# Building the one-hot rows of the expert gates eight tokens at a time

### What is the reference?

```python
eidx = i1 * N_KEYS + i2                      # (T, 128): the chosen experts
gates = jax.nn.softmax(sc, axis=-1)          # (T, 128): their gates
act = gelu(einsum('cd,ced->ce', x, u_emb[eidx]))
out = einsum('ce,ced->cd', gates * act, v_emb[eidx])
```

### What was edited?

`hot1` and `hot2` become one tile each, of 16 tokens in two runs of eight. VectorE makes `hot1` for a run with one comparison of 128 x 1024, without the gate; ScalarE then multiplies each token's 128 columns by the gate in place, eight instructions a run. `hot2` of a run is made either by GpSimd (eight instructions, as before) or by VectorE (one comparison): GpSimd has all runs of the first 128 tokens and every second run of the last 128.

```diff
             def make_hots(t):
-                on_pool = not (b == 1 and t % 2)
-                hots[t] = [self.event("hot1"), self.event("hot2_g" if on_pool else "hot2_v")]
-                self.add(Hots(t, on_pool, hot_free[t % N_HOT], hots[t][0], hots[t][1], copied))
+                r = t // HOT_RUN
+                on_pool = b == 0 or r % 2 == 0
+                eq, two = self.event("hot_eq"), self.event("hot2_g" if on_pool else "hot2_v")
+                one = self.event("hot1")
+                hots[r] = [one, two]
+                self.add(Hots(t, on_pool, hot_free[r % len(hot_free)], eq, one, two, copied))
...
+def keys_and_choices(M, which, p):
+
+    shape = [P, HOT_RUN, N_KEYS]
+    return (M.row("iota").unsqueeze(1).broadcast_to(shape),
+            M.by_choice[:, which, p.t:p.t + HOT_RUN].unsqueeze(2).broadcast_to(shape))
...
 # ScalarE
+    def hots(p):
+        for k in range(HOT_RUN):
+            one = M.hot1[:, (p.t + k) % N_HOT, :]
+            a.own()
+            a.wait_ge(*p.eq)
+            e.activation(one, one, ACT.Copy, scale=M.by_choice[:, 2, p.t + k:p.t + k + 1]
+                         ).then_inc(a.sem("hot1" if k == HOT_RUN - 1 else None), 1)
...
 # VectorE
-        e.tensor_scalar(M.hot1[h][:], iota, M.by_choice[:, 0, p.t:p.t + 1], M.by_choice[:, 2, p.t:p.t + 1],
-                        ALU.is_equal, ALU.mult).then_inc(v.sem("hot1"), 1)
+        e.tensor_tensor(M.hot1[:, run_of(p), :], *keys_and_choices(M, 0, p), ALU.is_equal).then_inc(v.sem("hot_eq"), 1)
         if not p.on_pool:
             v.own()
-            e.tensor_scalar(M.hot2[h][:], iota, M.by_choice[:, 1, p.t:p.t + 1], None,
+            e.tensor_tensor(M.hot2[:, run_of(p), :], *keys_and_choices(M, 1, p),
                             ALU.is_equal).then_inc(v.sem("hot2_v"), 1)
...
 # GpSimd
-        if p.on_pool:
-            h = p.t % N_HOT
+        for t in range(p.t, p.t + HOT_RUN) if p.on_pool else ():
```

More of the change, by code:

```diff
@@ L46 @@
 NEG = -1e30
-N_RAW, N_SPLIT, N_HOT = 2, 3, 16
+N_RAW, N_SPLIT, N_HOT, HOT_RUN = 2, 3, 16, 8
 COLS = [("conv_w", 4 * LT), ("conv_b", LT), ("fwd_ba", LT), ("fwd_bx", LT), ("fwd_lam", LT),
@@ L145, in __init__ @@
         self.by_choice = at("by_choice", o + 16 * KB, [P, 3, S])
-        self.hot1 = [at(f"hot1_{i}", o + 512 * i, [P, N_KEYS]) for i in range(N_HOT)]
-        self.hot2 = [at(f"hot2_{i}", scr + 16 * KB + 512 * i, [P, N_KEYS]) for i in range(N_HOT)]
+        self.hot1 = at("hot1", o, [P, N_HOT, N_KEYS])
+        self.hot2 = at("hot2", scr + 16 * KB, [P, N_HOT, N_KEYS])
         self.stage = [at(f"g_stage{i}", scr + 8 * KB * i, [P, PARTS, PT, PT]) for i in range(2)]
@@ L241 @@
 TurnChoices = namedtuple("TurnChoices", "b bank free picked turned copied after")
-Hots = namedtuple("Hots", "t on_pool free one two turned")
+Hots = namedtuple("Hots", "t on_pool free eq one two turned")
 HotProduct = namedtuple("HotProduct", "t4 bank free ready done staged stage_free")
@@ L287 @@
     "act": ("hi main_a flip_hi lru_gate lru_tanh lru_exp lru_sqrt soft_exp pt_a k_twice sq ss soft_a lru_square rec_a "
-            "ylru_hi pq_copied pick_exp choices_copied staged gate_hi renewed sigmoid z_hi hid_hi"),
+            "ylru_hi pq_copied pick_exp choices_copied hot1 staged gate_hi renewed sigmoid z_hi hid_hi"),
     "dve": ("lo main_v flip_lo mean xn roped lru_half lru_done biased necked pt_v out_rows soft_v ylru lru_mean "
-            "ylru_lo att_rows routed best pick_begun picked hot1 hot2_v gated gate_lo x_final kr qr z_sum z_lo hid_lo"),
+            "ylru_lo att_rows routed best pick_begun picked hot_eq hot2_v gated gate_lo x_final kr qr z_sum z_lo hid_lo"),
     "pool": "rooted lru_input hot2_g",
@@ L763, in experts @@
         stage_free = [in_columns, in_columns]
-        hot_free = [xn_rows + all_scored for _ in range(N_HOT)]
+        hot_free = [xn_rows + all_scored for _ in range(N_HOT // HOT_RUN)]
         def pick_choices(b):
@@ L794, in make_hots @@
             def make_hots(t):
-                on_pool = not (b == 1 and t % 2)
-                hots[t] = [self.event("hot1"), self.event("hot2_g" if on_pool else "hot2_v")]
-                self.add(Hots(t, on_pool, hot_free[t % N_HOT], hots[t][0], hots[t][1], copied))
+                r = t // HOT_RUN
[4 more added lines that the diff above has]
+                self.add(Hots(t, on_pool, hot_free[r % len(hot_free)], eq, one, two, copied))
+                hot_free[r % len(hot_free)] = []
             def product(t4):
@@ L802, in product @@
                 done, staged = self.event("hot_done"), self.event("staged")
-                self.add(HotProduct(t4, bank, free, hots[t4 + 2] + hots[t4 + 3], done, staged, stage_free[s]))
+                self.add(HotProduct(t4, bank, free, hots[t4 // HOT_RUN], done, staged, stage_free[s]))
                 self.give(bank, staged)
-                for k in range(4):
-                    hot_free[(t4 + k) % N_HOT] = [done]
+                hot_free[t4 // HOT_RUN % len(hot_free)].append(done)
                 if at_t + 4 == PT:
@@ L812, in product @@
                     g_written.append(w)
-            for step in range(P // 8 + 1):
-                t = b * P + 8 * step
+            for step in range(P // HOT_RUN + 1):
+                t = b * P + HOT_RUN * step
                 if step:
@@ L818, in build_g @@
                     product(t - 4)
-                if step < P // 8:
-                    for k in range(8):
-                        make_hots(t + k)
+                if step < P // HOT_RUN:
+                    make_hots(t)
                 yield
@@ L1200, in play, with run_of @@
             assert engine != self.engine or plan.count[name] == self.made.get(name, 0), name
+def run_of(p):
+    return slice(p.t % N_HOT, p.t % N_HOT + HOT_RUN)
+def keys_and_choices(M, which, p):
+    shape = [P, HOT_RUN, N_KEYS]
+    return (M.row("iota").unsqueeze(1).broadcast_to(shape),
+            M.by_choice[:, which, p.t:p.t + HOT_RUN].unsqueeze(2).broadcast_to(shape))
 def sync_program(e, plan, sems):
@@ L1355, in hot_product @@
             h = (p.t4 + k) % N_HOT
-            m = e.matmul(M.bank[p.bank][:, k * P:(k + 1) * P], M.hot2[h][:], M.hot1[h][:], start=True, stop=True)
+            m = e.matmul(M.bank[p.bank][:, k * P:(k + 1) * P], M.hot2[:, h, :], M.hot1[:, h, :], start=True, stop=True)
         m.then_inc(t.sem("hot_done"), 1)
@@ L1690, in scalar_program @@
                   AttNorm: att_norm, PqScore: pq_score, PickBegin: pick_begin, TurnChoices: turn_choices,
-                  HotProduct: hot_product, Gate: gate, Renew: renew, Sigmoid: sigmoid})
+                  Hots: hots, HotProduct: hot_product, Gate: gate, Renew: renew, Sigmoid: sigmoid})
 def vector_program(e, plan, sems):
@@ L2109, in hots @@
     def hots(p):
-        h, iota = p.t % N_HOT, M.row("iota")
         v.own()
@@ L2190, in hots @@
                 g.wait_ge(*event)
-            e.tensor_scalar(M.hot2[h][:], M.row("iota"), M.by_choice[:, 1, p.t:p.t + 1], None,
-                            ALU.is_equal).then_inc(g.sem("hot2_g"), 1)
+            e.tensor_scalar(M.hot2[:, t % N_HOT, :], M.row("iota"), M.by_choice[:, 1, t:t + 1], None, ALU.is_equal
+                            ).then_inc(g.sem("hot2_g" if t == p.t + HOT_RUN - 1 else None), 1)
     e.memset(M.minus_half[:], -0.5).then_inc(g.sem(), 1)
```

### What does the profiler show before the change?

The page is one execution under the profiler, slowest core; times in us unless marked ns, Lnnn a source line. Parts: engine busy times, 40 slices in busy tenths (PEclk is TensorE's granted clock), DMA queues, the critical chain, the costliest instruction groups (busy, mean ns, idle before and its releaser), DMA issues. The chain is left out here.

```text
span 3565.5 us, 51338 instructions
## 1 busy us (share of the span) xinstructions
PE 3384.5 (95%) x21920; PEld 3095.3 (87%) x21920; DVE 2021.1 (57%) x2168; ACT 1465.6 (41%) x1545; POOL 197.3 (6%) x237
## 2 busy tenths in 40 slices
PE   7888998887999999999999989999999999999999
PEld 6676898887999999999987878779998899989997
DVE  5676589985454545454555554555545544444444
ACT  4554443433343433333333344544444433333332
POOL 0000003741000000000000000100000000000000
PEclk9898999998999999999999999999999999999999
DMA  5323444554555555555545544434455455555555
GB/s 193 142 102 111 177 158 162 167 191 175 213 189 213 189 212 189 211 187 210 187 183 216 189 173 148 168 128 147 166 178 189 161 182 181 187 197 180 189 181 173
DMA packets 103410, 632.27 MB, mean 177 GB/s; under 512 B 9872, under 2 KB 26896, under 8 KB 30608
## 3 DMA queue, kind: packets, MB, share of 16 engines
q1 hardware_dynamic: 103184, 629.00, 49.8%
HBM read 610.08 MB, written 18.87 MB: 176 GB/s over the span
## 5 line engine op out<-in xcount | busy, mean ns | idle before, releaser
L1700 DVE TENSOR_TENSOR w_lo<-w_raw,w_hi 128x2048 fp32r<-128x2048 f32 (+1 forms) x552 | 1262.4, 2289 | 1134.9 <-ACT w_hi L1372 1134.4
L1372 ACT ACTIVATE w_hi<-w_raw 128x2048 fp32r<-128x2048 f32 (+1 forms) x552 | 1051.6, 1907 | 687.6 <-PE bank L1241 502.3
L1239 PE MATMUL bank<-h_hi,w_hi 128*128 128x256 f32 x4480 | 1283.5, 286 | 14.5 <-DVE w_lo L1700 14.4
L1240 PE MATMUL bank<-h_lo,w_hi 128*128 128x256 f32 x4480 | 1275.6, 285 | 0.0
L1241 PE MATMUL bank<-h_hi,w_lo 128*128 128x256 f32 x4480 | 1274.9, 285 | 0.0
L1239 PEld LDWEIGHTS bank<-h_hi,w_hi 128*128 128x128 f32 x4480 | 868.2, 194 | 16.9 <-issue 10.2
L1240 PEld LDWEIGHTS bank<-h_lo,w_hi 128*128 128x128 f32 x4480 | 867.9, 194 | 0.4
L1241 PEld LDWEIGHTS bank<-h_hi,w_lo 128*128 128x128 f32 x4480 | 867.5, 194 | 0.0
L1239 PE MATMUL bank<-w_hi,hid_e_hi 128*128 128x512 f32 x896 | 349.5, 390 | 7.5 <-DVE w_lo L1700 7.5
L1240 PE MATMUL bank<-w_lo,hid_e_hi 128*128 128x512 f32 x896 | 349.1, 390 | 0.0
L1241 PE MATMUL bank<-w_hi,hid_e_lo 128*128 128x512 f32 x896 | 349.0, 390 | 0.0
(11 more groups left out here) (258 smaller groups left out, 2763.4 us busy)
## 6 DMA issues: line engine op xcount, KB each, us to landing
w_raw<-in_u_cols SPq DMA_DIRECT2D x128, 1024.0 KB, 4.8
w_raw<-in_v_rows SPq DMA_DIRECT2D x128, 1024.0 KB, 4.8
w_raw<-in_w_gu SPq DMA_DIRECT2D x88, 1024.0 KB, 4.8
w_raw<-in_w_down SPq DMA_DIRECT2D x44, 1024.0 KB, 4.8
w_raw<-in_w_gate SPq DMA_DIRECT2D x40, 1024.0 KB, 4.8
w_raw<-in_w_dil SPq DMA_DIRECT2D x24, 1024.0 KB, 4.8
w_raw<-in_w_out SPq DMA_DIRECT2D x16, 1024.0 KB, 4.8
w_raw<-in_w_pq SPq DMA_DIRECT2D x16, 1024.0 KB, 4.9
```

The source lines that it names most:

```text
L1239: e.matmul(out, st[0], mv[0], start=first, stop=False)
L1240: e.matmul(out, st[0], mv[1], start=False, stop=False)
L1372: e.activation(M.w_hi[p.i % N_SPLIT][:, 0:p.n], M.w_raw[p.i % N_RAW][:, 0:p.n], ACT.Copy).then_inc(a.sem("hi"), 1)
L1700: e.tensor_tensor(M.w_lo[s][:, 0:p.n], M.w_raw[r][:, 0:p.n], M.w_hi[s][:, 0:p.n].bitcast(F32), ALU.subtract).then_inc(v.sem("lo"), 1)
```

### What were the times without the change?

| what | before |
|---|---|
| time, median of 3 (lowest to highest) | 3566.16 us (3565.51 to 3567.79) |
| profiled execution, its time / its span | 3567.26 us / 3565.5 us |
| busy over the span: TensorE, VectorE, ScalarE, GpSimd | 95%, 57%, 41%, 6% |
| one-hot instructions and products lie in | 577 to 828 us |
| 600 to 650 us: TensorE, VectorE, ScalarE, GpSimd busy | 41.75, 46.58, 16.89, 35.30 us of 50 |
| 800 to 850 us: the same | 30.98, 29.74, 13.18, 10.81 us of 50 |
| copies to `g_stage` with no column between, 813.29 to 822.10 us | one in about 2.2 us |

### What was expected?

TensorE was taken to bound the kernel, but VectorE to set the pace between 577 and 828 us. Losses of 43, 16 and 8 us sum to 67, some 8 perhaps hidden: 3625 us expected, between 3585 and 3652.

### What happened to the run time?

The kernel now needs 2.9% more time.

The changed kernel takes 3669.45 us (3668.53 to 3669.65, median of 4) where the kernel before takes 3566.20 us: a ratio of 1.0286, 95% interval 1.0274 to 1.0297, 103 us slower. The forecast was slower, 3625 us with a range to 3652 us. Its direction and its mechanism came true; the time lies outside the range.

The account below looks back on a forecast made before the run.

Parts of the forecast that it names:

- VectorE sets the pace in the first 128 tokens, and one comparison of 128 x 1024 takes 1.23 us: Between 577 and 828 us VectorE's list sets the pace; one comparison replaces eight of 3.11 us, about 1.9 us a run saved.
- VectorE idles in each run for the scalings and `w_hi`: First 128 tokens: VectorE idles 2.65 + 1.91 us a run and gains 1.9; some 2.7 us longer, times 16, 43 us.
- Eight scalings take 2.65 us: On ScalarE: eight added instructions a run, priced from one of 128 x 128 at 0.313 us, about 2.65 us with gaps.
- Products in the last 128 tokens cost 16 us more beside columns and 8 us more behind them: Last 128 tokens: 3.2 us more for each of five columns; then about 5.9 us instead of 4.4 over some 5 runs.
- Chunks split ahead hide some 8 us: Work already split ahead may hide some 8 us of the 67 us summed loss.
- The strongest way to the other side: Scaling fits beside routing, `w_hi` in time: about 1 us gained in each of 16 steps, 3540 us; faster by over 0.2%: 0.11.

### Why the prediction had the direction right and the size wrong

The change made the kernel 103 us slower because it put ScalarE's scalings ahead of the next chunk's `w_hi` in ScalarE's order, and made them wait for VectorE's comparison. `w_hi` and `w_lo` are the two parts of a weight chunk; VectorE makes `w_lo` from ScalarE's `w_hi`. That closes a ring: comparison, scaling, `w_hi`, `w_lo`, routing, next comparison. It is gone through once for each run, which is eight tokens. With nothing changed but the place, the scalings behind `w_hi` for the first 128 tokens, the kernel fell from 3669.5 to 3606.3 us and the stretch of these tokens from 220.8 to 157.2 us, less than the 166.0 us before the change. The other 48 us lie in the last 128 tokens, and making those token by token again, as before the change, gave 48.3 us back (3606.3 to 3558.0 us). There each run's products wait at once for scalings that ScalarE starts only after its copies. With each run's rows listed ahead of the products and copies of the run before, the part of the last 128 tokens was 24.8 us shorter, about half of it; how the rest divides was not measured as a whole.

The steps that failed are sizes: the price of a scaling, the price and the number of the runs behind the last column, and the work that was to be hidden. Step by step:

- **VectorE sets the pace in the first 128 tokens, and one comparison of 128 x 1024 takes 1.23 us.** Right: it took 1.25 us, against 3.11 us for the eight that it replaces. With the scalings out of the ring this was a gain of 9 us.
- **VectorE idles in each run for the scalings and `w_hi`.** Right as a mechanism: VectorE waited 5.36 us for `w_hi` in a run, 87.0 us over the first 128 tokens, where it had waited 4.0 us in all before. Forecast were 4.56 us in a run and 43 us for the stretch; it lost 54.9 us. The scalings' higher price, 0.79 us in each of 16 runs, is 12.6 us, all of that difference.
- **Eight scalings take 2.65 us.** Too small: 3.44 us. The size came from an exponential of the same shape, 0.313 us, whose instruction does not take a factor for each partition from memory. With a constant as the factor one took 0.309 us, with the token's gates 0.401, and the kernel was 23.7 us faster with the constant. The wait of each for the one before adds to it: without those waits eight took 2.44 us.
- **Products in the last 128 tokens cost 16 us more beside columns and 8 us more behind them.** Right in kind, too small: 23.3 and 25.9 us. A column with sixteen tokens took 17.0 us where 14.2 were forecast. Behind the last column there were seven runs, not five, and each took 7.6 to 8.0 us, not 5.9. The scalings are 0.8 us of that; most of the rest is the clock. TensorE, idle for some 4 us before each run's products, had a granted clock of 0.65 in that stretch, and the products took 3.75 us; with multiplications of the identity in that gap the granted clock was 1.00 while the products ran, they took 2.05 us, a run 6.27 us, and the kernel 11.8 us less. The 5.9 us of the forecast leave some 2 us for the products, their time at the 2.4 GHz level, though the change itself made the gaps.
- **Chunks split ahead hide some 8 us.** Wrong: outside the three stretches the kernel took only 2.9 us less, and in the first 128 tokens the loss is the forecast one with the true price of the scalings, with nothing hidden. TensorE's products already waited for VectorE's rows before the change, 22.5 us over those tokens.

The forecast was 44.5 us too low. The scaling's 23.7 us, the clock's 11.8 us and the 8 us that were not hidden come near that. They were measured one at a time and not together, and the two runs more behind the last column are in none of them, so this is a tally and not a full account.

- **The strongest way to the other side, that the scaling fits beside the routing and `w_hi` comes in time**, did not happen in this order, but it is what the other order gives: columns of 8.1 to 8.6 us in most of the first stretch, and 9 us gained there where about 16 were named.

One more loss was hidden behind ScalarE. With the gates multiplied by VectorE, eight tokens at a time, the kernel still took 3595.8 us. GpSimd's eight comparisons in the last 128 tokens took 8.96 us and more beside VectorE's long instructions, against 5.2 us before, and TensorE waited 37.2 us for them there. With that work on VectorE as well the kernel took 3561.9 us. In the changed kernel itself TensorE waited only 1.7 us for GpSimd, because the scalings came later still. Beside columns every second run's products also took 3.75 us in the changed kernel; what a column's 17.0 us owe to the clock alone was not measured.

### What carries over to other kernels?

Work that moves to an engine with room is placed in that engine's order: before counting its time, write down what stands behind it there and who waits for that; if the moved work waits for the engine that it relieves, look for a ring. The remedy can be one place in the list: the same scalings, placed behind the work that the other engine needs next, turned a loss of 55 us in their stretch into a gain of 9. Take the price of an instruction from a row with the same operands, and price TensorE at the clock that the new gaps leave it.

### What did the runs show of the hardware that was not expected?

- An operand of one value for each partition, read from memory, lengthened a ScalarE instruction of 128 x 128 from 0.309 to 0.401 us; a wait for the instruction before it lengthened eight of them from 2.44 to 3.44 us.
- GpSimd's comparisons of 128 x 128 stretch beside VectorE's long instructions with two inputs: five beside five of 1.23 to 1.27 us took 1.21 to 1.64 us each, and the three that followed with VectorE idle 0.60 us each.
- Multiplications that nobody uses, placed in TensorE's gap of some 4 us, shortened the products behind the gap from 3.75 to 2.05 us (granted clock 0.50 and 1.00 while they ran) and the kernel by 11.8 us.
